# A decoder layer on 8 cores: order of POOL's row requests, the queue of half a weight unit, and the engine of one rounding

## The chip, the cores and the metric

The kernel runs on the 8 cores of one Trainium2 chip. Every core computes its own 128 of the 1024 tokens; nothing is exchanged between cores, but every core needs keys and values of all tokens, so each one loads all the weights. The metric is the device time in microseconds of the slowest core.

## The reference, cut to what is computed

```python
def reference(x, p, ...):                 # x: (1, 1024, 1024)
    h = x
    z = rmsnorm(h, mix_pre_norm) @ w_in   # q, k, v, f_logit, g
    log_f = log_sigmoid(f_logit + b_forget)
    att = fox_attention(q, k, v, log_f)   # 8 heads of 64; score + c[t] - c[s], c = cumsum(log_f), causal
    gm = chunked_spatial_gating(g, gm_w_s, gm_b_s, gm_v_norm)
    g_att, g_gm = split(mix_out_norm)
    mixed = concat(rmsnorm(att, g_att), rmsnorm(gm, g_gm))
    h = h + rmsnorm(mixed @ w_out, mix_post_norm)
    a, b = split(rmsnorm(h, ffn_pre_norm) @ w_ffn_in)
    h = h + rmsnorm((silu(a) * b) @ w_ffn_out, ffn_post_norm)
    e = rmsnorm(p @ w_ple, ple_norm)
    return h + sigmoid(rmsnorm(h) @ w_ple_gate) * e
```

The forget gate's cumulative sum makes one row of 1024 numbers a head. It is added to the scores of all 128 queries: that is the bias row below.

## The kernel before, in words

**Products.** Each fp32 operand is split in a high part (rounded to fp32r) and a low part (the rest), and each product is three: high by high, low by high, high by low (lines 423, 424, 425, `products`). ScalarE makes the high parts (`high_parts`, lines 790 and 793), VectorE the low parts (`low_parts`, lines 1082 and 1087), POOL the low parts of five units (line 401). The semaphores `high_made` and `split_made` count them.

**Loads.** The weights come as 104 units of 128x1024 fp32, with the eight transposed blocks of x in between at the start (`STREAM`). SyncE asks for them in that order (`load`, line 312), each into a raw slot, once the unit that was there before has been split. The very first x block and the first weight unit are cut in halves of 512 columns: `head` holds the first four token groups of the x block with the gate's weights (line 315), its other half follows (line 316); ScalarE's own queue asks for both halves of the first weight unit (lines 759 and 760).

**Start.** TensorE warms up on 45 small products, then `first_keys` (line 516) makes six products of the first halves: high by high for two banks, then, behind `first_split`, the weights' low part, then x's low part. ScalarE's `first_highs` rounds x half, weights half, x half, weights half (lines 773, 777), VectorE's `first_lows` follows in the same order (lines 1058, 1062). Then the keys of all tokens, forget gates, values, and the core's own queries and gMLP rows.

**Attention.** For each head TensorE makes the scores (`scores`, lines 590 to 594), VectorE adds the bias row, scales and takes the extreme (`score`, line 1226), ScalarE exponentiates (line 902), TensorE turns the probabilities (`turn_probs`, line 606), ScalarE and VectorE move them out (lines 909, 1235), TensorE multiplies them by the values (`attend`, line 615). In head step 3 VectorE also multiplies the gMLP rows by `gain_mix` (line 1257, `gm_ready`), behind its sixth score step and the low part of one W_out unit; in step 4 TensorE turns these rows (`turn`, line 621), and their first product with W_out stands ahead of the last head (`one_unit`, line 423 on `gm_t`).

**POOL's queue.** Bias rows and gains reach the 128 partitions by broadcast requests (`row`, line 332, 512 KB each). There are eight bias rows and five buffers for them. POOL works through a list in program order:

```python
for hd in range(HEADS):
    if hd == len(bias):
        pool.wait_ge(unit_used, V_DONE)
        pool.dma_start(p_raw[:, :, :], p_t).then_inc(p_in, 16)
        pool.wait_ge(split_made, LAST_IN_X + 1)
        row(gain_mix, gains[G_MIX:G_MIX + 1, :], gain_mix_in)
    if hd >= len(bias):
        pool.wait_ge(scored, hd - len(bias) + 1)
    row(bias[hd % len(bias)], c_scratch[hd:hd + 1, :], bias_in[hd % len(bias)])
```

`scored` counts VectorE's score steps: the sixth row goes into the buffer that the first step frees. `LAST_IN_X` is the place in `STREAM` of the last unit whose raw slot lies in the space of x; `gain_mix` lies there too, so its row may come only when VectorE has split that unit (line 1087 on `raw_x`).

Behind the attention come W_out, the residual, the feed-forward part in 11 chunks (units 30 to 95), and the gate.

Of the kernel before, what the change touches and what calls it, by code (L numbers as in the profile page):

```python
# [27 lines left out]
P = 128  # L28
# [4 lines left out]
BANK = 512  # L33
UNIT = 1024
# [68 lines left out]
RAW = raw_slots()  # L103
LAST_IN_X = max(i for i, (slot, _, _) in enumerate(RAW) if X_SLOT <= slot < KEY_SLOT)
# [14 lines left out]
def build_trunk(nc, x_t, x, x_head, weights, b_forget, p_t, ws_t, reach, gains, gm_gain,  # L119
# [10 lines left out]
    w_split = [place(f"w_split{s}", [2, UNIT], fp32r, 8 * s) for s in range(SPLIT_SLOTS)]  # L130
# [8 lines left out]
    xs = place("xs", [CHUNKS, 2, KT, P], fp32r, 96)  # L139
# [8 lines left out]
    gain_mix = place("gain_mix", [D_MODEL], fp32, 136)  # L148
# [63 lines left out]
    def sem(name):  # L212
        return nc.alloc_semaphore(name)

    raw_in = [sem(f"raw_in{s}") for s in range(SLOTS)]
    first_in = [sem(f"first_in{i}") for i in range(2)]
    first_high, first_split = sem("first_high"), sem("first_split")
    high_made, split_made, pool_split, unit_used = (sem(n) for n in ("high_made", "split_made", "pool_split", "unit_used"))
    bf_in, ws_in, keep_in, penalty_in, gain_gm_in, p_in = (
        sem(n) for n in ("bf_in", "ws_in", "keep_in", "penalty_in", "gain_gm_in", "p_in"))  # L220
# [74 lines left out]
    with block:  # L295

        @block.sync
        def _(sp):
            def load(i):
                kind, n = STREAM[i]  # L300
                slot, _, before = RAW[i]
                if kind == "x":
                    pass
                elif before is not None:
                    sp.wait_ge(split_made, before + 1)
                elif slot >= VALUE_SLOT:
                    sp.wait_ge(pv_done, HEADS)
                elif slot >= KEY_SLOT:
                    sp.wait_ge(scores_done, slot - KEY_SLOT + 1)
                elif slot >= X_SLOT:  # L310
                    sp.wait_ge(unit_used, U_V + (slot - X_SLOT) // 2 + 1)
                sp.dma_start(raw[slot], as_slot(slot, x_t[n] if kind == "x" else weights[n])).then_inc(raw_in[slot], 16)


            sp.dma_start(head[:, :], x_head).then_inc(first_in[0], 16)
            sp.dma_start(raw[RAW[0][0]][:, BANK:UNIT], x_t[0][:, BANK:UNIT]).then_inc(raw_in[RAW[0][0]], 16)
            for i in range(2, AT["w", U_V + 4]):
                load(i)
            sp.dma_start(x_own[:, :], x[:, :]).then_inc(x_own_in, 16)
            for i in range(AT["w", U_V + 4], len(STREAM)):  # L320
                load(i)
            for c in range(2):
                if c == 0:
                    sp.wait_ge(first_row_ready, 1)
                sp.wait_ge(row_ready, (1, len(DVE_PARTS))[c])
                sp.dma_start(out[:, c * BANK:(c + 1) * BANK], y[:, c * BANK:(c + 1) * BANK]).then_inc(stored, 16)
            sp.wait_ge(stored, 32)

        @block.gpsimd
        def _(pool):  # L330
            def row(dst, src, done):
                pool.dma_start(dst[:, :], src.partition_broadcast(P)).then_inc(done, 16)
# [37 lines left out]
            for hd in range(HEADS):  # L370
                if hd == len(bias):

                    pool.wait_ge(unit_used, V_DONE)
                    pool.dma_start(p_raw[:, :, :], p_t).then_inc(p_in, 16)

                    pool.wait_ge(split_made, LAST_IN_X + 1)
                    row(gain_mix, gains[G_MIX:G_MIX + 1, :], gain_mix_in)
                if hd >= len(bias):
                    pool.wait_ge(scored, hd - len(bias) + 1)
                row(bias[hd % len(bias)], c_scratch[hd:hd + 1, :], bias_in[hd % len(bias)])  # L380
            row(gain_post, gains[G_POST:G_POST + 1, :], gain_post_in)
            row(gain_ffn, gains[G_FFN:G_FFN + 1, :], gain_ffn_in)
            pool.wait_ge(unit_used, U_GU + 4)
# [37 lines left out]
        def _(pe):  # L421
# [85 lines left out]
            def first_keys():  # L507

                w, tok = w_split[0], slice(0, 4)
                pe.wait_ge(first_high, 2)  # L510
                for part in range(3):
                    if part == 1:
                        pe.wait_ge(first_split, 2)
                    for b in (0, 2):
                        at = b // 2 * P
                        nc.tensor.matmul(ps[:, b, :].rearrange("p (c t) -> p c t", c=4),
                                         w[:, (0, 1, 0)[part], at:at + P], xs[:, tok, (0, 0, 1)[part], 0, :],
                                         start=part == 0, stop=False)

            for k in range(KT):  # L520
# [235 lines left out]
        def _(act):  # L756
            step = Steps(act, act_step)
            first_unit = raw[RAW[1][0]]
            act.dma_start(first_unit[:, 0:BANK], weights[0][:, 0:BANK]).then_inc(first_in[1], 16)
            act.dma_start(first_unit[:, BANK:UNIT], weights[0][:, BANK:UNIT]).then_inc(raw_in[RAW[1][0]], 16)  # L760

            act.wait_ge(consts_made, 5)
            step(act.activation(stat["gm"][0], eps[:, 0:1], ACT.Sqrt))
# [2 lines left out]
            def first_highs():  # L766

                for half in range(2):
                    cols_ = slice(half * BANK, (half + 1) * BANK)
                    for i in range(2):  # L770
                        act.wait_ge(first_in[i] if half == 0 else raw_in[RAW[i][0]], 16)
                        if i == 0:
                            ins = act.activation(xs[:, 4 * half:4 * half + 4, 0, 0, :],
                                                 first_tokens(half).rearrange("p (c t) -> p c t", t=P),
                                                 ACT.Copy, scale=cols[:, 0:1])
                        else:
                            ins = act.activation(w_split[0][:, 0, cols_], raw[RAW[1][0]][:, cols_], ACT.Copy)
                        ins.then_inc(first_high if half == 0 else high_made, 1)
# [266 lines left out]
        def _(dve):  # L1045
# [2 lines left out]

            def first_lows():

                for half in range(2):
                    cols_ = slice(half * BANK, (half + 1) * BANK)
                    for i in range(2):
                        dve.wait_ge(*((first_high, i + 1) if half == 0 else (high_made, i + 1)))
                        first_unit = raw[RAW[1][0]]
                        if i == 0:
                            at = slice(4 * half, 4 * half + 4)
                            ins = dve.scalar_tensor_tensor(
                                out=xs[:, at, 1, 0, :], in0=first_tokens(half).rearrange("p (c t) -> p c t", t=P),
                                scalar=cols[:, 0:1], in1=xs[:, at, 0, 0, :].bitcast(fp32), op0=ALU.mult, op1=ALU.subtract)  # L1060
                        else:
                            ins = dve.tensor_tensor(w_split[0][:, 1, cols_], first_unit[:, cols_],
                                                    w_split[0][:, 0, cols_].bitcast(fp32), ALU.subtract)
                        ins.then_inc(first_split if half == 0 else split_made, 1)
# [402 lines left out]
```

## Time and profile before

| | |
|---|---|
| median of 3 runs (lowest to highest) | 309.33 us (309.08 to 310.62) |
| the profiled execution: time, span of its slowest core | 309.42 us, 307.2 us |
| spans of the 8 cores | 299.3 to 307.2 us |
| PE, DVE, ACT, POOL busy on core 0 | 92%, 72%, 65%, 13% of the span |
| chain that ended last, by engine | PE 76%, DVE 9%, DMA 5%, ACT 4%, issue 3%, POOL 1% |
| the chain's largest DMA pieces | `bias<-c_scratch` 3%, `head<-x_head` 2% |
| bytes moved, mean rate | 67.89 MB, 221 GB/s |

PE is TensorE, DVE VectorE, ACT ScalarE, SP SyncE; "ACTq" or "SPq" is that engine's queue. A line number is one of the kernel before, and can be that of a helper that serves many tiles, so a row is known by its tile. In a timeline, what stands in brackets is how long the engine was idle before the row, and what ended that. The chain of waits gives what lies on the path at the end, the busy shares what each engine did in sum; a stage is read from the timeline of its own stretch.

### The profile page before, as it was taken

Reading aid. Unit: us, or ns where it says so; the run is one execution under the profiler, and the core shown is the slowest. Engines: PE = TensorE matmul, PEld = TensorE weight load, DVE = VectorE, ACT = ScalarE, POOL = GpSimd, SP = SyncE. Lnnn points to the kernel's source line nnn. Section 1 sums busy time; section 2 is a strip of 40 time slices with the busy share of each in tenths; the row PEclk is TensorE's granted clock in tenths of the full one; section 3 lists DMA queues with packets and bytes.
Section 4 is the critical chain, followed back from the end, with each engine's and each line's share of the span. In section 5 each row is a group of like instructions: output and inputs, shape, how many; then the busy total and the mean of one; then the engine's idle time right before and its main releaser. Section 6 shows DMA issues by size and latency. Waiting matters only on the chain.

```text
span 307.2 us, 3854 instructions; the slowest of 8 cores (299.3 to 307.2 us)
## 1 busy us (share of the span) xinstructions
PE 283.9 (92%) x1427; PEld 231.0 (75%) x1427; DVE 221.1 (72%) x248; ACT 201.1 (65%) x265; POOL 38.8 (13%) x46
## 2 busy tenths in 40 slices
PE   6899999999999999999399947889999999999994
PEld 5577788888888888889299735568887888888674
DVE  0889519937530059884575798889998999998885
ACT  2968316644512589965273943798889888888892
POOL 3120200000040000004044093300000000000042
PEclk9799999999999999999779995999999999999999
DMA  6999400042159996106967999999999999999201
GB/s 156 325 307 340 152 2 0 1 138 87 52 147 231 287 284 235 70 0 106 264 247 243 291 301 349 330 354 343 332 314 327 337 356 336 326 316 367 119 1 68
DMA packets 24514, 67.89 MB, mean 221 GB/s; under 512 B 2232, under 2 KB 8376, under 8 KB 24496
## 3 DMA queue, kind: packets, MB, share of 16 engines
q1 hardware_dynamic: 21936, 59.29, 59.1%
q0 software_dynamic: 2272, 7.83, 9.2%
q10 hardware_dynamic: 288, 0.52, 0.7%
q8 instruction: 11, 0.18, 0.2%
q14 instruction: 7, 0.06, 0.1%
HBM read 67.08 MB, written 0.56 MB: 220 GB/s over the span
## 4 chain that ended last, share of the span: by engine, by line
PE 76%; DVE 9%; DMA 5%; ACT 4%; issue 3%; POOL 1%; DVEq 0%; ACTq 0%
PE ps L423 22%; PE ps L425 21%; PE ps L424 21%; DMA bias<-c_scratch 3%; PE ps L615 2%; DMA head<-x_head 2%; ACT w_split L793 2%; DVE y_both L1307 2%; DVE w_split L1087 2%; PE ps L606 1%; DVE y_both L1293 1%; PE ps L475 1%; PE ps L473 1%; DVE h L1320 1%; POOL w_split L401 1%
## 5 line engine op out<-in xcount | busy, mean ns | idle before, releaser
L1087 DVE TENSOR_TENSOR w_split<-raw_late,w_split 128x1024 fp32r<-128x1024 f32 x55 | 65.6, 1221 | 5.4 <-ACT w_split L793 3.2
L1087 DVE TENSOR_TENSOR w_split<-raw,w_split 128x1024 fp32r<-128x1024 f32 x37 | 46.9, 1279 | 30.7 <-ACT w_split L793 30.2
L793 ACT ACTIVATE w_split<-raw_late 128x1024 fp32r<-128x1024 f32 x60 | 62.3, 1058 | 4.1 <-PE ps L425 4.1
L793 ACT ACTIVATE w_split<-raw 128x1024 fp32r<-128x1024 f32 x37 | 38.9, 1058 | 24.0 <-PE ps L425 22.1
L423 PE MATMUL ps<-w_split,h_t 128*128 128x512 f32 (+1 forms) x112 | 44.5, 398 | 1.9 <-POOL w_split L401 1.2
L425 PE MATMUL ps<-w_split,h_t 128*128 128x512 f32 (+1 forms) x112 | 42.6, 381 | 0.0
L424 PE MATMUL ps<-w_split,h_t 128*128 128x512 f32 (+1 forms) x112 | 42.5, 379 | 0.0
L423 PE MATMUL ps<-w_split,xs 128*128 128x512 f32 x88 | 34.4, 390 | 0.0
L425 PE MATMUL ps<-w_split,xs 128*128 128x512 f32 x88 | 34.3, 389 | 0.0
L424 PE MATMUL ps<-w_split,xs 128*128 128x512 f32 x88 | 34.2, 389 | 0.0
L401 POOL TENSOR_TENSOR w_split<-raw_late,w_split 128x1024 fp32r<-128x1024 f32 x5 | 13.3, 2661 | 114.8 <-ACT w_split L793 114.8
L423 PEld LDWEIGHTS ps<-w_split,h_t 128*128 128x128 f32 x112 | 21.4, 191 | 7.9 <-issue 1.7
L423 PE MATMUL ps<-xs,w_split 128*128 128x512 f32 x62 | 25.0, 403 | 0.0
L424 PE MATMUL ps<-xs,w_split 128*128 128x512 f32 x62 | 24.7, 398 | 0.0
L425 PE MATMUL ps<-xs,w_split 128*128 128x512 f32 x62 | 24.6, 397 | 0.0
L425 PEld LDWEIGHTS ps<-w_split,h_t 128*128 128x128 f32 x112 | 21.4, 191 | 4.2
L424 PEld LDWEIGHTS ps<-w_split,h_t 128*128 128x128 f32 x112 | 21.4, 191 | 3.2
L425 PEld LDWEIGHTS ps<-w_split,xs 128*128 128x128 f32 x88 | 16.5, 188 | 3.5
L423 PEld LDWEIGHTS ps<-w_split,xs 128*128 128x128 f32 x88 | 16.5, 188 | 3.4
L424 PEld LDWEIGHTS ps<-w_split,xs 128*128 128x128 f32 x88 | 16.5, 188 | 3.3
L902 ACT ACTIVATE probs<-probs,neg_max 128x1024 f32<-128x1024 f32 x8 | 9.2, 1151 | 12.9 <-DVE neg_max L1226 12.9
L423 PE MATMUL ps<-w_split,hid_t 128*128 128x512 f32 x44 | 17.3, 394 | 0.0
(212 smaller groups left out, 506.9 us busy)
## 6 DMA issues: line engine op xcount, KB each, us to landing
raw_late<-weights SPq DMA_DIRECT2D x60, 512.0 KB, 12.5
raw<-weights SPq DMA_DIRECT2D x37, 512.0 KB, 11.1
bias<-c_scratch POOLq DMA_DIRECT2D x8, 512.0 KB, 13.1
raw_late<-x_t SPq DMA_DIRECT2D x7, 512.0 KB, 13.0
raw_x<-weights SPq DMA_DIRECT2D x6, 512.0 KB, 14.1
raw<-weights ACTq DMA_DIRECT2D x2, 256.0 KB, 6.8
ws<-ws_t POOLq DMA_DIRECT2D x1, 512.0 KB, 8.3
x_own<-x SPq DMA_DIRECT2D x1, 512.0 KB, 6.8
```

Source lines behind the costliest of these rows:

```text
L401: pool.tensor_tensor(w[:, 1, :], raw[RAW[AT["w", u]][0]], w[:, 0, :].bitcast(fp32), ALU.subtract).then_inc(pool_split, 1)
L423: nc.tensor.matmul(bank, a_high, b_high, start=first, stop=False)
L424: nc.tensor.matmul(bank, a_low, b_high, start=False, stop=False)
L425: return nc.tensor.matmul(bank, a_high, b_low, start=False, stop=last)
L473: nc.tensor.matmul(rows[0:LOW_AT + HEADS], wf_split[:, k, :], xs[:, tok, 0, k, :], start=k == 0, stop=False, skip_group_check=True)
L475: mm = nc.tensor.matmul(rows[0:HEADS], wf_split[:, k, 0:HEADS], xs[:, tok, 1, k, :], start=False, stop=k == KT - 1, skip_group_check=True)
L606: mm = nc.tensor.transpose(ps[:, 4 + half, kb % 4 * P:(kb % 4 + 1) * P], probs[hd % 3][:, kb * P:(kb + 1) * P], ident[:, :])
L615: mm = nc.tensor.matmul(ps[:, 6, ch], probs_t[hd % 2][:, kb, :], values_sb[:, kb, ch], start=kb == 0, stop=kb == CHUNKS - 1)
L793: ins = act.activation(as_slot(slot, w_split[n % SPLIT_SLOTS][:, 0, :]), raw[slot], ACT.Copy)
L902: act.activation(probs[hd % 3][:, :], probs[hd % 3][:, :], ACT.Exp, scale=-1.0, bias=neg_max[:, hd:hd + 1], accum_out=row_sum[:, hd:hd + 1 ...
L1087: ins = dve.tensor_tensor(as_slot(slot, w[:, 1, :]), raw[slot], as_slot(slot, w[:, 0, :].bitcast(fp32)), ALU.subtract)
L1307: dve.scalar_tensor_tensor(out=dst[:, quarter], in0=rows[:, quarter], scalar=scale[:, 0:1], in1=residual[:, quarter], op0=ALU.mult, op1=AL ...
```

## The change

Three edits. POOL asks for `gain_mix`, with its wait, behind the last bias row and no longer ahead of the sixth. The second half of the first weight unit is asked by SyncE, third in its queue, and no longer by ScalarE. The high part of that unit's first half is made by VectorE with a copy (`first_w_high` tells TensorE and VectorE itself), ScalarE leaves it out; and TensorE's six first products come in the order high by high, high weights by low x, low weights by high x, each pair behind its own count of `first_split`.

```diff
--- before.py
+++ after.py
@@ -214,7 +214,7 @@
 
     raw_in = [sem(f"raw_in{s}") for s in range(SLOTS)]
     first_in = [sem(f"first_in{i}") for i in range(2)]
-    first_high, first_split = sem("first_high"), sem("first_split")
+    first_high, first_w_high, first_split = sem("first_high"), sem("first_w_high"), sem("first_split")
     high_made, split_made, pool_split, unit_used = (sem(n) for n in ("high_made", "split_made", "pool_split", "unit_used"))
     bf_in, ws_in, keep_in, penalty_in, gain_gm_in, p_in = (
         sem(n) for n in ("bf_in", "ws_in", "keep_in", "penalty_in", "gain_gm_in", "p_in"))
@@ -314,6 +314,7 @@
 
             sp.dma_start(head[:, :], x_head).then_inc(first_in[0], 16)
             sp.dma_start(raw[RAW[0][0]][:, BANK:UNIT], x_t[0][:, BANK:UNIT]).then_inc(raw_in[RAW[0][0]], 16)
+            sp.dma_start(raw[RAW[1][0]][:, BANK:UNIT], weights[0][:, BANK:UNIT]).then_inc(raw_in[RAW[1][0]], 16)
             for i in range(2, AT["w", U_V + 4]):
                 load(i)
             sp.dma_start(x_own[:, :], x[:, :]).then_inc(x_own_in, 16)
@@ -372,12 +373,11 @@
 
                     pool.wait_ge(unit_used, V_DONE)
                     pool.dma_start(p_raw[:, :, :], p_t).then_inc(p_in, 16)
-
-                    pool.wait_ge(split_made, LAST_IN_X + 1)
-                    row(gain_mix, gains[G_MIX:G_MIX + 1, :], gain_mix_in)
                 if hd >= len(bias):
                     pool.wait_ge(scored, hd - len(bias) + 1)
                 row(bias[hd % len(bias)], c_scratch[hd:hd + 1, :], bias_in[hd % len(bias)])
+            pool.wait_ge(split_made, LAST_IN_X + 1)
+            row(gain_mix, gains[G_MIX:G_MIX + 1, :], gain_mix_in)
             row(gain_post, gains[G_POST:G_POST + 1, :], gain_post_in)
             row(gain_ffn, gains[G_FFN:G_FFN + 1, :], gain_ffn_in)
             pool.wait_ge(unit_used, U_GU + 4)
@@ -507,14 +507,15 @@
             def first_keys():
 
                 w, tok = w_split[0], slice(0, 4)
-                pe.wait_ge(first_high, 2)
+                pe.wait_ge(first_high, 1)
+                pe.wait_ge(first_w_high, 1)
                 for part in range(3):
-                    if part == 1:
-                        pe.wait_ge(first_split, 2)
+                    if part > 0:
+                        pe.wait_ge(first_split, part)
                     for b in (0, 2):
                         at = b // 2 * P
                         nc.tensor.matmul(ps[:, b, :].rearrange("p (c t) -> p c t", c=4),
-                                         w[:, (0, 1, 0)[part], at:at + P], xs[:, tok, (0, 0, 1)[part], 0, :],
+                                         w[:, (0, 0, 1)[part], at:at + P], xs[:, tok, (0, 1, 0)[part], 0, :],
                                          start=part == 0, stop=False)
 
             for k in range(KT):
@@ -757,7 +758,6 @@
             step = Steps(act, act_step)
             first_unit = raw[RAW[1][0]]
             act.dma_start(first_unit[:, 0:BANK], weights[0][:, 0:BANK]).then_inc(first_in[1], 16)
-            act.dma_start(first_unit[:, BANK:UNIT], weights[0][:, BANK:UNIT]).then_inc(raw_in[RAW[1][0]], 16)
 
             act.wait_ge(consts_made, 5)
             step(act.activation(stat["gm"][0], eps[:, 0:1], ACT.Sqrt))
@@ -767,8 +767,8 @@
 
                 for half in range(2):
                     cols_ = slice(half * BANK, (half + 1) * BANK)
-                    for i in range(2):
-                        act.wait_ge(first_in[i] if half == 0 else raw_in[RAW[i][0]], 16)
+                    for i in range(1 if half == 0 else 2):
+                        act.wait_ge(first_in[0] if half == 0 else raw_in[RAW[i][0]], 16)
                         if i == 0:
                             ins = act.activation(xs[:, 4 * half:4 * half + 4, 0, 0, :],
                                                  first_tokens(half).rearrange("p (c t) -> p c t", t=P),
@@ -1048,10 +1048,15 @@
 
             def first_lows():
 
+                dve.wait_ge(first_in[1], 16)
+                dve.tensor_copy(w_split[0][:, 0, 0:BANK], raw[RAW[1][0]][:, 0:BANK]).then_inc(first_w_high, 1)
                 for half in range(2):
                     cols_ = slice(half * BANK, (half + 1) * BANK)
                     for i in range(2):
-                        dve.wait_ge(*((first_high, i + 1) if half == 0 else (high_made, i + 1)))
+                        if half == 0:
+                            dve.wait_ge((first_high, first_w_high)[i], 1)
+                        else:
+                            dve.wait_ge(high_made, i + 1)
                         first_unit = raw[RAW[1][0]]
                         if i == 0:
                             at = slice(4 * half, 4 * half + 4)
```

POOL's queue in the attention. Before (`bias_91` to `bias_95` are the five buffers):

```order
L332 DMA bias_95<-c_scratch 128x1024
L374 DMA p_raw<-p_t 128x256
L332 DMA gain_mix<-gains 128x1024
L332 DMA bias_91<-c_scratch 128x1024
L332 DMA bias_92<-c_scratch 128x1024
L332 DMA bias_93<-c_scratch 128x1024
L332 DMA gain_post<-gains 128x1024
L332 DMA gain_ffn<-gains 128x1024
L332 DMA gain_ffn_post<-gains 128x1024
```

and changed:

```order
L333 DMA bias_95<-c_scratch 128x1024
L375 DMA p_raw<-p_t 128x256
L333 DMA bias_91<-c_scratch 128x1024
L333 DMA bias_92<-c_scratch 128x1024
L333 DMA bias_93<-c_scratch 128x1024
L333 DMA gain_mix<-gains 128x1024
L333 DMA gain_post<-gains 128x1024
L333 DMA gain_ffn<-gains 128x1024
L333 DMA gain_ffn_post<-gains 128x1024
```

The row of gain_mix has moved behind three bias rows; the rest stands as it stood.

VectorE's first instructions, before (`w_split_49` holds both parts of the first weight unit, `raw_53` its raw form, `raw_late_57` the second half of x):

```order
L1058 SCALAR_TENSOR_TENSOR xs<-head,xs 128x4x128
L1062 TENSOR_TENSOR w_split_49<-raw_53,w_split_49 128x512
L1058 SCALAR_TENSOR_TENSOR xs<-raw_late_57,head,xs 128x4x128
L1062 TENSOR_TENSOR w_split_49<-raw_53,w_split_49 128x512
L1082 SCALAR_TENSOR_TENSOR xs<-raw_late_58,head,xs 128x8x128
L1082 SCALAR_TENSOR_TENSOR xs<-raw_late_59,head,xs 128x8x128
```

and changed:

```order
L1052 CAST w_split_49<-raw_53 128x512
L1063 SCALAR_TENSOR_TENSOR xs<-head,xs 128x4x128
L1067 TENSOR_TENSOR w_split_49<-raw_53,w_split_49 128x512
L1063 SCALAR_TENSOR_TENSOR xs<-raw_late_57,head,xs 128x4x128
L1067 TENSOR_TENSOR w_split_49<-raw_53,w_split_49 128x512
L1087 SCALAR_TENSOR_TENSOR xs<-raw_late_58,head,xs 128x8x128
L1087 SCALAR_TENSOR_TENSOR xs<-raw_late_59,head,xs 128x8x128
```

One copy (`CAST`) is new ahead of the first low part of x.

ScalarE's first instructions, before:

```order
L759 DMA raw_53<-weights 128x512
L760 DMA raw_53<-weights 128x512
L763 ACT_TABLE_LOAD
L763 ACTIVATE stats<-eps 128x1
L773 ACTIVATE xs<-head 128x4x128
L777 ACTIVATE w_split_49<-raw_53 128x512
L773 ACTIVATE xs<-raw_late_57,head 128x4x128
L777 ACTIVATE w_split_49<-raw_53 128x512
```

and changed:

```order
L760 DMA raw_53<-weights 128x512
L763 ACT_TABLE_LOAD
L763 ACTIVATE stats<-eps 128x1
L773 ACTIVATE xs<-head 128x4x128
L773 ACTIVATE xs<-raw_late_57,head 128x4x128
L777 ACTIVATE w_split_49<-raw_53 128x512
L817 ACTIVATE wf_split<-head 128x8x8
```

One request and one of the two roundings of `w_split_49` are gone from ScalarE; the request stands on SyncE's queue, between the second half of x and the second x block.

## Rows read from the trace of the kernel before

**Rows 1.** Span and mean granted clock of each core.

```profile
core 0: 307.2 us, clock 0.972
...
core 5: 305.9 us, clock 0.982
```

**Rows 2.** List of waits, core 0: in total, times, longest.

```profile
DVE probs L1226 <- DMA bias<-c_scratch: 7.9, 1, 7.9
```

**Rows 3.** Timeline of POOL, core 0: start, duration, instruction, [idle before <-releaser].

```profile
138.16 0.53 POOL L332 DMA_DIRECT2D gain_mix<-gains  x1 [28.28 <-DVE w_split L1087]
138.68 0.53 POOL L332 DMA_DIRECT2D bias<-c_scratch  x1
```

**Rows 4.** Timeline of VectorE, core 0, attention.

```profile
127.50 1.22 DVE L1226 CUSTOM_DVE_ANT_0 probs<-ps,bias 128x1024 f32<-128x1024 f32 x1
...
149.22 1.22 DVE L1226 CUSTOM_DVE_ANT_0 probs<-ps,bias 128x1024 f32<-128x1024 f32 x1 [7.88 <-DMA bias<-c_scratch]
...
151.51 0.69 DVE L1257 TENSOR_TENSOR gv<-gm,gain_mix 128x512 f32<-128x512 f32 x1
```

**Rows 5.** Timeline of TensorE, core 0: turn of the gMLP rows, first W_out product.

```profile
152.25 1.11 PE L621 MATMUL ps<-ident,gv 128*128 128x128 f32 x4 [5.32 <-DVE gv L1257]
...
161.10 0.48 PE L423 MATMUL ps<-w_split,gm_t 128*128 128x512 f32 x1
```

**Rows 6.** Windows, core 0: us, busy PE, PEld, DVE, ACT, POOL, PEclk, DMA share, GB/s.

```profile
127.00:141.30 14.30, 14.30 (x107) 12.35 (x107) 12.30 (x19) 11.44 (x19) 3.14 (x7) 1.00 0.02 7
149.20:162.00 12.80, 9.75 (x61) 8.94 (x62) 10.88 (x13) 8.50 (x14) 3.81 (x2) 0.73 0.71 245
202.00:285.00 83.00, 83.00 (x374) 67.62 (x373) 77.41 (x81) 70.15 (x84) 0.00 (x0) 1.00 1.01 337
```

**Rows 7.** Timeline of TensorE, the same two places, core 1, then core 5.

```profile
147.12 0.66 PE L621 MATMUL ps<-ident,gv 128*128 128x128 f32 x4 [1.80 <-DVE gv L1257]
...
154.14 0.48 PE L423 MATMUL ps<-w_split,gm_t 128*128 128x512 f32 x1
...
151.91 1.11 PE L621 MATMUL ps<-ident,gv 128*128 128x128 f32 x4 [3.63 <-DVE gv L1257]
...
160.20 0.48 PE L423 MATMUL ps<-w_split,gm_t 128*128 128x512 f32 x1
```

**Rows 8.** DMA requests of POOL, core 0: size, us to landing; last the first five bias rows.

```profile
gain_mix<-gains POOLq DMA_DIRECT2D x1, 512.0 KB, 6.2
...
gain_post<-gains POOLq DMA_DIRECT2D x1, 512.0 KB, 15.3
...
DMA to landing us min/median/max: 10.0/13.1/16.7
```

**Rows 9.** Timelines of ScalarE, VectorE, TensorE, core 5, start.

```profile
7.68 0.72 ACT L773 ACTIVATE xs<-head 128x512 fp32r<-128x512 f32 x1 [4.44 <-DMA head<-x_head]
...
10.37 0.68 DVE L1062 TENSOR_TENSOR w_split<-raw,w_split 128x512 fp32r<-128x512 f32 x1
...
8.97 2.94 PE L516 MATMUL ps<-xs,w_split 128*128 128x512 f32 x6 [1.56 <-ACT w_split L777]
11.71 0.63 PE L423 MATMUL ps<-xs,w_split 128*128 128x512 f32 x1
```

**Rows 10.** ScalarE's requests and landing, core 5; x_t blocks requested from 1.6 us, core 0.

```profile
0.82 0.42 ACTq L759 DMA_DIRECT2D raw<-weights  x1
1.26 0.45 ACTq L760 DMA_DIRECT2D raw<-weights  x1
...
raw<-weights ACTq DMA_DIRECT2D x1, 256.0 KB, 7.0
...
raw_late<-x_t SPq DMA_DIRECT2D x2, 512.0 KB, 8.8
```

**Rows 11.** Windows, core 5, keys.

```profile
14.00:38.00 24.00, 24.00 (x104) 16.75 (x103) 18.26 (x16) 14.42 (x15) 3.27 (x5) 1.00 0.84 269
```

**Rows 12.** Windows, core 1, feed-forward part.

```profile
202.00:285.00 83.00, 82.30 (x396) 66.69 (x395) 76.17 (x86) 69.59 (x88) 0.00 (x0) 1.00 0.94 311
```

## The prediction

> **What bounds the kernel now.** I read the spans of the cores first: core 0 ends last with 307.2 us, core 5 follows with 305.9 [rows 1]. The profiled execution took 309.42 us, so 2.22 us lie around the slowest span; the median of the runs shown, 309.33, is 0.09 below it. Next comes the list of waits. The reader should see one that stands out in the attention part: VectorE sits 7.9 us until a bias row lands [rows 2]. POOL's timeline says why the row is late: the request for gain_mix waits 28.28 us for the end of one of VectorE's low parts and leaves at 138.16; the sixth bias row, free to go long before, stands behind it and leaves at 138.68 [rows 3]. VectorE's timeline gives the rest: the first score step starts at 127.50 and takes 1.22, so the buffer which the sixth row goes into is free at 128.7; the step that needs the row starts at 149.22 after 7.88 us of idleness, so VectorE was ready at 141.34 [rows 4]. TensorE's timeline says what of this is on the path: it works until 146.93 (152.25 less 5.32), then idles until VectorE has made the gained gMLP rows [rows 5]. The windows give a second loss behind the first: between 149.2 and 162 us core 0 has a granted clock of 0.73, so part of the stretch at 1.2 GHz in place of 2.4, where it had 1.00 before; the fall follows the idle 5.32 us [rows 6]. From the turn of the gMLP rows to the first W_out product core 0 needs 8.85 us (152.25 to 161.10), core 5 8.29 (151.91 to 160.20), but core 1, which idled only 1.80, needs 7.02 (147.12 to 154.14) [rows 5, 7].
>
> **Part one, the order of POOL's rows.** Nothing is added: gain_mix is asked behind bias rows six to eight, instead of ahead of them. Each request holds POOL about 0.53 us [rows 3]. The sixth row now waits for the first score step only, so it leaves at about 128.8; the seventh and eighth follow the second and third steps. In that time the DMA engines are nearly empty: from 127 to 141.3 their busy share is 0.02 [rows 6]. How long a row lands under just these conditions no row shows. The bounds are 6.2 us (gain_mix, asked into empty engines) and 16.7 us (the slowest of the first five, asked together among weight loads) [rows 8]. I take 6.2, since the emptiness is what it shares with this case: the row lands at 135.0, 6.3 us before 141.34. The 7.88 us on VectorE go.
>
> What is late next? gain_mix is. Its own condition comes true at 138.16 as before; the eighth bias row needs the third score step, which VectorE makes ahead of the low part that gain_mix waits for, so it is asked first. With 6.2 us gain_mix lands at 144.36. VectorE's new order: score step and low part from 141.34 to 143.63 (2.29, as from 149.22 to 151.51), then the product with gain_mix at 144.36, ready at 145.05 (0.69) [rows 4]. So VectorE waits 0.7 us, but TensorE comes for it at 146.93 only. The row may take 8.0 us before TensorE feels it. Behind gain_mix now stand gain_post and gain_ffn, whose products are first read behind all of the attention, and three bias rows no longer stand ahead of those two: no cost.
>
> On core 0 this takes away 5.32 us of idle time and, as the engine no longer idles ahead of that stretch, 8.85 - 7.02 = 1.83 us of slow clock: 7.15 us, 307.2 to 300.05. On core 5: 3.63 + (8.29 - 7.02) = 4.90 us, 305.9 to 301.0. Core 5 becomes the slowest, and only its share counts. That VectorE and ScalarE can keep the 7.02 is my choice; core 1 kept it while its row came late.
>
> **Parts two and three, the start.** On core 5 ScalarE makes the high part of x from 7.68 to 8.40, then that of the weights; TensorE starts at 8.97 [rows 9]. Now VectorE copies the weights. They are requested at 0.82 and land 7.0 us later, at 7.82 [rows 10]. The trace has no such copy. Bounds: near 0, and 0.68 us, VectorE's subtraction on the same 128x512 [rows 9]; I take 0.68, the nearest row. It ends at 8.50, about with ScalarE's x at 8.40, and TensorE starts there, 0.47 earlier. Its six products take 2.74 us (8.97 to 11.71), so the next group starts at 11.24. The new order of the terms helps: the products with x's low part need only VectorE's first subtraction, so four are ready ahead of the weights' low part, where two were. VectorE's chain, which ended at 11.05 (10.37 + 0.68), moves by less than 0.1 [rows 9] and stays ahead of 11.24. Gain on core 5: 0.47.
>
> The weights' second half moves from ScalarE's queue to third place on SyncE's, and pushes each later load back by one request, 0.45 us [rows 10]. TensorE is busy for 24.00 of the 24 us from 14 to 38 [rows 11], so I cost this at nothing; without that cover it would be 0.45. The half itself must land by about 9.7, as VectorE takes it at 10.37 and ScalarE needs some 0.7 for its high part before [rows 9]. When it lands from SyncE's third place, requested at about 1.7 (1.26 + 0.45), no row shows. Bounds: no later than now, and 8.8 us, the median of the second and third token blocks, of twice its bytes, asked from that place on core 0 [rows 10]: 10.5, 0.8 too late. I take the middle, 9.6: no loss.
>
> The Trainium skill (Trainium Kernel Development and Optimization, Key Constraints) says that transfers of SyncE, ScalarE and POOL share 16 DMA engines and interleave, and that a second issuing engine saves only issue time; by that the half would land just one request later, and the sum would stay. By the 8.8 us alone the forecast would be 0.8 higher.
>
> Sum: 305.9 - 4.90 - 0.47 = 300.5 on core 5, plus 2.22: **302.7 us**, 2.2% faster. Its own range is 301.0 (slow clock in the start goes too, or the stretch takes less than 7.02) to 304.
>
> **The rivals.** *A row is still late.* If the sixth row takes 16.7 us, it lands at 145.5; VectorE then has the gained rows 2.98 us later (2.29 + 0.69), at 148.5, TensorE idles 1.6 us and may lose up to 1.83 to the clock: of core 0's 7.15 us between 3.7 and 5.6 are left: 303.8 to 305.7. The same comes of a gain_mix that takes 10.5 (the row asked next after it left at 138.68 and let VectorE go at 149.22): ready at 149.4, 2.5 us of idleness. Against both: the empty engines.
>
> *The gain is given back in the feed-forward part.* Core 0 moves 337 GB/s from 202 to 285 us with full DMA engines, core 1, seven us ahead, 311 at 0.94 [rows 6, 12]. If two cores in step get only the mean of this, 324, core 0's 28.0 MB take 86.3 us in place of 83: +3.3, 306.0. Against it: TensorE is busy for 83.00 of these 83 us, so no load ends last there.
>
> *gain_mix becomes the wait, and a longer one: slower.* It now stands last of four. Where gain_post stood in a train behind four rows, it landed after 15.3 us [rows 8]. At that price gain_mix lands at 153.46 and the gained rows are ready at 154.2, against 152.2 now: +2.0, 311.4. Slower begins at a landing of 13.3 us. For it: its place in the queue. Against it: the three rows ahead leave over some 5 us, one score step each, and not at once. The Trainium skill (SBUF — State Buffer, the box on the "DVE blocks DMA" trap) holds that a copy between fp32 tiles on VectorE locks POOL out of writing descriptors; its figures are 0.62 us for a POOL transfer alone and 3.1 beside a copy, by which a row would slip an estimated 2.5 us. The trace has POOL's requests at 0.53 us each while VectorE worked [rows 3].
>
> *The change does not do it:* some other wait on POOL holds the sixth row as long. In POOL's new order only the wait for a score stands ahead of it; 309.4.
>
> **How the numbers follow.** Forecast 0.80, a row still late 0.10, given back 0.05, slower 0.03, nothing 0.02. About 0.5% is what a measurement of this kernel can tell from no change. The first three are faster by more: 0.95; same 0.02; slower 0.03. The range 301.0 to 305.5 holds the forecast and most of the late rows; the rest, some 0.13, is left out.
>
> **What would show it.** Right: the list of waits has no wait of VectorE for a bias row and 0 to 1 us for gain_mix; TensorE comes to the turn of the gMLP rows without idling; the granted clock there is 1.00; from the turn to W_out it is near 7.0 us on every core; a core that starts late ends last, near 300.5. TensorE's first real product comes 0.8 us after ScalarE starts on x, not 1.3. Wrong: TensorE idles over 1 us ahead of the turn; ScalarE waits for raw weights after 200 us; or core 1 gains much more or less than its 1.80 us and the start's share.

## The result

| | before | changed |
|---|---|---|
| median, lowest, highest | 309.34, 309.08, 310.62 us (4 runs) | 301.57, 300.68, 303.42 us (4 runs) |
| profiled execution: time, slowest span | 309.42, 307.2 us | 303.42, 301.2 us |
| ratio, 95% interval | | 0.9746 (0.9698 to 0.9794) |

The kernel is 2.5% faster, 7.8 us between the medians; 302.7 us was forecast. The profiled execution of the changed kernel is its slowest of the four. In some executions, whatever the kernel, the cores of one die (0 to 3 or 4 to 7) are granted less clock than the others and the time is longer; ratios and intervals leave these out, and the set of e5 to e8 has none, as nearly all of its executions were such.

Of the cores' view after the change four cores (span, mean granted clock); [rows 1] has cores 0 and 5 of before:

```profile
core 0: 299.7 us, clock 0.983
...
core 3: 301.2 us, clock 0.983
core 4: 297.4 us, clock 0.988
core 5: 298.3 us, clock 0.988
```

Core 0 has lost 7.5 us, core 5 7.6, and all cores but 0 and 3 end between 297.4 and 298.5 us. The core that ends last is one that the prediction did not have: core 3.

POOL's timeline on core 0 after the change, to be held against [rows 3]:

```profile
129.14 0.53 POOL L333 DMA_DIRECT2D bias<-c_scratch  x1 [19.13 <-DVE neg_max L1231]
130.28 0.53 POOL L333 DMA_DIRECT2D bias<-c_scratch  x1 [0.62 <-DVE neg_max L1231]
134.06 0.53 POOL L333 DMA_DIRECT2D bias<-c_scratch  x1 [3.25 <-DVE neg_max L1231]
138.26 0.53 POOL L333 DMA_DIRECT2D gain_mix<-gains  x1 [3.67 <-DVE w_split L1092]
```

The sixth row leaves at 129.14 and no longer at 138.68, right behind the first score step; the seventh and the eighth follow one score step each, and gain_mix leaves at 138.26, 0.1 us later than it did. Its condition was the last to come true here too.

The DMA view's requests: the eighth bias row and gain_mix on core 0, and gain_mix on core 5 (size, us to landing); [rows 8] answers:

```profile
bias<-c_scratch POOLq DMA_DIRECT2D x1, 512.0 KB, 4.1
...
gain_mix<-gains POOLq DMA_DIRECT2D x1, 512.0 KB, 6.4
...
gain_mix<-gains POOLq DMA_DIRECT2D x1, 512.0 KB, 6.8
```

VectorE's timeline on core 0, as [rows 4]:

```profile
127.61 1.23 DVE L1231 CUSTOM_DVE_ANT_0 probs<-ps,bias 128x1024 f32<-128x1024 f32 x1
...
141.81 1.22 DVE L1231 CUSTOM_DVE_ANT_0 probs<-ps,bias 128x1024 f32<-128x1024 f32 x1 [0.37 <-PE ps L595]
...
144.75 0.69 DVE L1262 TENSOR_TENSOR gv<-gm,gain_mix 128x512 f32<-128x512 f32 x1 [0.32 <-DMA gain_mix<-gains]
```

The wait for a bias row is gone. Before the score step that needs the sixth row VectorE now waits 0.37 us for TensorE's scores, so TensorE sets the pace there. The wait for gain_mix that was foreseen is there, 0.32 us. TensorE's timeline and the windows of core 0, as [rows 5] and [rows 6]:

```profile
146.87 0.61 PE L622 MATMUL ps<-ident,gv 128*128 128x128 f32 x4
...
153.55 0.47 PE L423 MATMUL ps<-w_split,gm_t 128*128 128x512 f32 x1
```

```profile
141.30:149.20 7.90, 7.90 (x64) 7.19 (x64) 5.26 (x9) 5.77 (x12) 0.00 (x0) 1.00 1.00 288
149.20:162.00 12.80, 12.80 (x98) 11.99 (x97) 8.39 (x12) 6.96 (x10) 6.97 (x4) 1.00 0.66 213
202.00:285.00 83.00, 82.29 (x395) 66.74 (x394) 76.22 (x86) 69.64 (x89) 0.12 (x1) 1.00 0.94 317
```

The turn of the gMLP rows has no idle time in brackets any more, W_out's first product comes 6.68 us behind it, and the granted clock is 1.00 where it was 0.73. This is the same on all eight cores: turn 19.26 to 19.27 us behind the first score step, W_out 6.68 behind the turn.

The start of core 5, ScalarE, VectorE and TensorE, as [rows 9]:

```profile
7.16 0.72 ACT L773 ACTIVATE xs<-head 128x512 fp32r<-128x512 f32 x1 [4.42 <-DMA head<-x_head]
...
7.30 0.43 DVE L1052 CAST w_split<-raw 128x512 fp32r<-128x512 f32 x1 [7.30 <-DMA raw<-weights]
...
9.85 0.81 DVE L1067 TENSOR_TENSOR w_split<-raw,w_split 128x512 fp32r<-128x512 f32 x1
...
7.93 2.12 PE L517 MATMUL ps<-xs,w_split 128*128 128x512 f32 x6 [0.52 <-ACT xs L773]
10.80 0.47 PE L423 MATMUL ps<-xs,w_split 128*128 128x512 f32 x1 [0.74 <-DVE w_split L1067]
```

VectorE's copy takes 0.43 us and is done before ScalarE's x. TensorE starts 0.77 us after ScalarE's x step begins, where it took 1.29, and the seventh product comes at 3.64, where it took 4.03.

Core 3 has a loss of its own, in ScalarE's and TensorE's timeline and in a window over it:

```profile
13.03 1.15 ACT L790 ACTIVATE xs<-raw_late,head 128x1024 fp32r<-128x1024 f32 x1 [1.97 <-DMA raw_late<-x_t]
...
17.92 0.56 PE L423 MATMUL ps<-xs,w_split 128*128 128x512 f32 x1 [2.59 <-DVE w_split L1092]
```

```profile
14.00:20.00 6.00, 3.41 (x12) 2.04 (x11) 5.78 (x5) 6.00 (x8) 0.00 (x0) 0.85 0.99 289
```

An x block lands late: it is asked at 2.7 us, as on every core, but takes 10.3 us to land, where the other seven cores have 7.9 to 9.8, and ScalarE waits 1.97 us for it. TensorE uses up its lead and idles 2.59 us ahead of 17.92, and from there some 3.3 us run at half clock (0.85 in the window, which ends ahead of the last of it). That core began early and still ends last, at 301.2.

### The profile page after: what moved, and what is told of

Read it like the earlier page. It is cut to its first block, busy times and chain, and to the rows that moved or that the text cites. A ratio compares the mean times of both kernels' runs of the same rounds, so it can differ in the third digit from the quotient of the medians.

```text
span 301.2 us, 3855 instructions; the slowest of 8 cores (297.4 to 301.2 us)
## 1 busy us (share of the span) xinstructions
PE 282.2 (94%) x1427; PEld 230.1 (76%) x1427; DVE 219.6 (73%) x249; ACT 200.0 (66%) x264; POOL 38.4 (13%) x46
## 4 chain that ended last, share of the span: by engine, by line
PE 80%; DVE 8%; ACT 4%; DMA 3%; issue 2%; POOL 1%; SPq 1%; ACTq 0%; DVEq 0%
PE ps L423 22%; PE ps L425 22%; PE ps L424 22%; PE ps L616 5%; DMA raw_late<-x_t 3%; PE ps L607 2%; ACT w_split L793 2%; DVE y_both L1312 2%; DVE w_split L1092 2%; DVE y_both L1298 1%; PE ps L595 1%; PE ps L591 1%; POOL w_split L401 1%; PE ps L475 1%; PE ps L473 1%
## 5 line engine op out<-in xcount | busy, mean ns | idle before, releaser
L1092 DVE TENSOR_TENSOR w_split<-raw,w_split 128x1024 fp32r<-128x1024 f32 x37 | 45.3, 1235 | 29.7 <-ACT w_split L793 29.2
L401 POOL TENSOR_TENSOR w_split<-raw_late,w_split 128x1024 fp32r<-128x1024 f32 x5 | 13.3, 2662 | 115.5 <-ACT w_split L793 115.5
L423 PEld LDWEIGHTS ps<-w_split,xs 128*128 128x128 f32 x88 | 16.5, 188 | 3.4
L424 PEld LDWEIGHTS ps<-w_split,xs 128*128 128x128 f32 x88 | 16.5, 188 | 3.4
L425 PEld LDWEIGHTS ps<-w_split,xs 128*128 128x128 f32 x88 | 16.5, 188 | 3.4
L423 PE MATMUL ps<-w_split,hid_t 128*128 128x512 f32 x44 | 17.3, 393 | 0.0
L425 PE MATMUL ps<-w_split,hid_t 128*128 128x512 f32 x44 | 17.2, 390 | 0.0
## 6 DMA issues: line engine op xcount, KB each, us to landing
bias<-c_scratch POOLq DMA_DIRECT2D x8, 512.0 KB, 11.1
```

Source lines behind the costliest of these rows:

```text
L401: pool.tensor_tensor(w[:, 1, :], raw[RAW[AT["w", u]][0]], w[:, 0, :].bitcast(fp32), ALU.subtract).then_inc(pool_split, 1)
L423: nc.tensor.matmul(bank, a_high, b_high, start=first, stop=False)
L424: nc.tensor.matmul(bank, a_low, b_high, start=False, stop=False)
L425: return nc.tensor.matmul(bank, a_high, b_low, start=False, stop=last)
L1092: ins = dve.tensor_tensor(as_slot(slot, w[:, 1, :]), raw[slot], as_slot(slot, w[:, 0, :].bitcast(fp32)), ALU.subtract)
```

## The experiments

Each edit is against the changed kernel, if nothing else is said. The first four ran on one chip, where the kernel before took 310.27 us.

**Part one alone, and parts two and three alone.** e1 is the kernel before with only this:

```diff
-                    pool.wait_ge(split_made, LAST_IN_X + 1)
-                    row(gain_mix, gains[G_MIX:G_MIX + 1, :], gain_mix_in)
...
+            pool.wait_ge(split_made, LAST_IN_X + 1)
+            row(gain_mix, gains[G_MIX:G_MIX + 1, :], gain_mix_in)
             row(gain_post, gains[G_POST:G_POST + 1, :], gain_post_in)
```

> The kernel before with POOL's new order of rows alone; the start as before. Theory (the rows carry the gain, the start is small): TensorE reaches the turn of the gMLP rows without idling and needs about 6.7 us from there to the first W_out product, on every core; time 302 to 303 us, ratio to before 0.977 to 0.982. Rival (the start carries a good part): over 304.5 us, ratio above 0.985.

e2 is the changed kernel with the same lines the other way round:

> The changed kernel with POOL's old order of rows; only the start differs from before. Theory: the wait for the sixth bias row is back with 4 to 8 us on VectorE and 1 to 5 on TensorE, so 308.8 to 309.5 us, ratio 0.998 to 1.000. Rival (the start carries a good part): under 307.5 us. A second rival, that the start's later loads cost something by themselves: above 309.8.

e1 took 303.04 us, ratio 0.9766 (0.9742 to 0.9791); TensorE did not idle ahead of the turn on any core and needed 6.68 us from there. e2 took 309.34 us, ratio 0.9970 (0.9954 to 0.9987). So the rows carry 7.2 us and the start 0.9 (0.4 to 1.4). The theory stands; both ratios lie a hair below the ranges given for them, and the start was worth a little more than the theory gave it. In e2 the wait is back on every core, 4.5 to 8.2 us on VectorE and 2.0 to 5.6 on TensorE; VectorE of core 7, which ended last:

```profile
149.14 1.22 DVE L1232 CUSTOM_DVE_ANT_0 probs<-ps,bias 128x1024 f32<-128x1024 f32 x1 [8.15 <-DMA bias<-c_scratch]
```

Behind it that core needs 9.50 us from the turn to W_out in place of 6.68: the slow clock is back with the idle time.

e1 shows something else too. ScalarE's wait, in the list of waits from 186 to 300 us, on core 6, its slowest core:

```profile
ACT w_split L792 <- DMA raw_late<-weights: 1.5, 1, 1.5
```

A weight unit of the feed-forward part lands late. The kernel before has no such wait on any core. From the first W_out product to the output request core 6 takes 143.3 us, six of the other seven 141.9 to 142.2, and core 0, which waits 1.0 us for such a unit, 142.5.

**The weights' second half back on ScalarE's queue.**

```diff
-            sp.dma_start(raw[RAW[1][0]][:, BANK:UNIT], weights[0][:, BANK:UNIT]).then_inc(raw_in[RAW[1][0]], 16)
...
+            act.dma_start(first_unit[:, BANK:UNIT], weights[0][:, BANK:UNIT]).then_inc(raw_in[RAW[1][0]], 16)
```

> The changed kernel with the weights' second half asked by ScalarE again (part two undone). Theory (pushing every load back by one request costs nothing): the same as the changed kernel within 0.3%, 301 to 302.5 us; from ScalarE's first x step to the seventh real product 3.65 us as in the changed kernel. Rival (the push made core 3's third x block 2 us late and its gap on TensorE): no core with such a gap in any round, slowest spans 298 to 299 every time, about 301.0 us.

302.86 us, ratio 0.9759 (0.9735 to 0.9784). Neither reading is confirmed in full. The queue costs or gives nothing that can be told in the time: e3's interval holds the ratio of the changed kernel, and the seventh product comes after 3.65 us on most cores, as there. On the spot the moved request does cost something: in the changed kernel ScalarE waits 0.4 to 0.9 us for the weights' second half on the early cores 1, 3, 4 and 6, and on no core of e3 or of the kernel before; of these cores only core 3 ended late. No core had a gap as long as core 3's in the profiled execution of e3, but core 4, an early one, stands 1.47 us at the same place, with the old queue; the slowest spans were 300.4 to 301.1 in four of its five executions, not 298 to 299. What sets them in the profiled one is late weight loads. Core 5, list of waits from 200 us:

```profile
ACT w_split L793 <- DMA raw_late<-weights: 2.8, 4, 1.1
```

Cores 1, 5 and 7, the ones that started late, need 142.8 to 143.5 us from W_out to the output, the others 141.6 to 142.2. So part of the gain can be given back in the feed-forward part, by at most 1.4 us in place of the rival's 3.3, in e1 and e3; in the changed kernel's profiled execution no core waits so. That cores in step are the reason, as the rival has it, no run shows.

**The sixth row late, all else as changed.**

```diff
+                if hd == len(bias):
+                    pool.wait_ge(split_made, LAST_IN_X + 1)
                 if hd >= len(bias):
                     pool.wait_ge(scored, hd - len(bias) + 1)
```

> The changed kernel with the sixth bias row held by gain_mix's condition (leaves at about 138.2 us), gain_mix still behind the eighth. Theory (what cost time was the row's late departure, and the slow clock follows the idle time): the row leaves at 138.2 and lands after 6.2, so VectorE idles about 3 us, not 4 to 8, but gain_mix now is fourth of a train and lands after 10 or more: the turn waits 1 to 5 us on TensorE, slow clock shows behind it on cores that idle over some 2 us, 304 to 308 us. Rival (the train behind gain_mix, not the late departure, was the cost): TensorE idles under 0.5 us, 302.5 us or less.

314.25 us, ratio 1.0123 (1.0091 to 1.0155): slower than before (the interval lies above 1), and beyond what was expected. The requests of core 3 and where they end:

```profile
bias<-c_scratch POOLq DMA_DIRECT2D x3, 512.0 KB, 8.5
gain_mix<-gains POOLq DMA_DIRECT2D x1, 512.0 KB, 18.1
```

```profile
145.05 1.22 DVE L1233 CUSTOM_DVE_ANT_0 probs<-ps,bias 128x1024 f32<-128x1024 f32 x1 [4.44 <-DMA bias<-c_scratch]
...
157.17 0.69 DVE L1264 TENSOR_TENSOR gv<-gm,gain_mix 128x512 f32<-128x512 f32 x1 [9.75 <-DMA gain_mix<-gains]
...
157.91 0.48 PE L624 MATMUL ps<-ident,gv 128*128 128x128 f32 x1 [11.71 <-DVE gv L1264]
```

The sixth row's late departure costs VectorE 4.44 us here and 0.84 to 4.47 over the eight cores, where some 3 were expected. In the kernel before, where the row left as late but right behind gain_mix, it was 3.8 to 7.9: there the row took 10.5 us to land on core 0 (138.68 to 149.22), so the old wait was late departure and slow landing together. But gain_mix, asked behind three bias rows within 1.6 us, lands 18.1 us after its request, VectorE waits 9.75 us for it and TensorE 11.71; on the eight cores it lands after 12.1 to 18.1 us and TensorE idles 5.7 to 11.7, where 1 to 5 were expected. The three bias rows themselves took 8.5 in the median. So gain_mix is cheap ahead of the train and dear behind it, and the order after is good only because the bias rows leave one by one, before gain_mix is asked.

**gain_mix third, behind two rows that nobody is waiting for.**

```diff
             pool.wait_ge(split_made, LAST_IN_X + 1)
-            row(gain_mix, gains[G_MIX:G_MIX + 1, :], gain_mix_in)
             row(gain_post, gains[G_POST:G_POST + 1, :], gain_post_in)
             row(gain_ffn, gains[G_FFN:G_FFN + 1, :], gain_ffn_in)
+            row(gain_mix, gains[G_MIX:G_MIX + 1, :], gain_mix_in)
```

It ran twice, in a set of four and again in a second set, with the changed kernel (e8, then e9), the kernel without part three (e7, then e10) and one with a wait less at the start (e6, then e11). Both sets ran on chips where no core had a mean granted clock above 0.942 in any execution, also with the kernel before, which took 325 us there. So each set is compared within itself; the first has no intervals, and nothing is concluded from it alone.

> The changed kernel itself, beside the others of this set on one chip. Theory: 301 to 302.5 us, from ScalarE's first x step to the gate logits (f_low) 29.2 to 29.5 us on cores that start late; at most a single core with a gap in the keys.

> The changed kernel with gain_mix asked behind gain_post and gain_ffn, all three after the same wait. Theory (a row in a train lands some 1 to 2 us after the one ahead, and there are 8.0 us before TensorE feels it): lands after 8 to 11 us, TensorE idles 0 to 3 us ahead of the turn, on the slowest cores 1 to 3 us and up to 1.8 more to the slow clock: 302 to 306 us. Rival (rows in a train overlap fully, the place costs nothing): as e8_after_again within 0.3 us.

First set: e8 316.46 us, e5 324.42, 8.0 more. Second set:

> The changed kernel itself, beside the next three on one chip, as the set before was disturbed in nearly every run. Theory: 301 to 302.5 us, from ScalarE's first x step to f_low 29.2 to 29.5 us on cores that start late.

> The changed kernel with gain_mix asked behind gain_post and gain_ffn. After the disturbed set, where gain_mix landed late on every core: TensorE idles 1 to 7 us ahead of the turn and slow clock follows on the cores that idle longest, 304 to 309 us. Rival (place in a train costs nothing where nothing else disturbs): within 0.3 us of e9_after_third.

e9 took 316.19 us, ratio 0.9732 (0.9705 to 0.9758), the same gain as on the faster chip; the 301 to 302.5 us and the 29.2 to 29.5 to f_low were expected for the full clock and both missed (30.6 to 31.6 to f_low). e12 took 323.96 us, ratio 0.9948 (0.9923 to 0.9973). Two rows ahead of it cost 7.8 us, nearly the whole gain. Core 7 of e12, its requests and the turn, then VectorE on core 2:

```profile
gain_post<-gains POOLq DMA_DIRECT2D x1, 512.0 KB, 5.1
gain_ffn<-gains POOLq DMA_DIRECT2D x1, 512.0 KB, 7.5
gain_mix<-gains POOLq DMA_DIRECT2D x1, 512.0 KB, 10.8
```

```profile
153.88 1.11 PE L622 MATMUL ps<-ident,gv 128*128 128x128 f32 x4 [4.58 <-DVE gv L1262]
```

```profile
150.69 1.73 DVE L1262 TENSOR_TENSOR gv<-gm,gain_mix 128x512 f32<-128x512 f32 x1 [3.35 <-DMA gain_mix<-gains]
```

On the eight cores gain_mix lands after 8.4 to 11.1 us, TensorE idles 2.5 to 4.6, and from the turn to W_out it needs 7.0 to 9.6 us. The product with gain_mix takes 0.82 to 2.08 us on the eight cores, where it took 0.69 in the changed kernel; why is open. The rival, that place in a train is free, falls. The theory's mechanism holds; the 8.0 us of the first set are more than its range allowed, the 7.8 of the second at its upper end. The two terms, idle time and slower stretch behind it, come to at most 7.3 us on one core of e12, and I have not traced the rest.

**Part three undone, the queue as changed** (ScalarE rounds both halves, the six products in the old order).

> The changed kernel with part three undone: ScalarE rounds both halves and the six products come in the old order; rows and the second half's queue as changed. Theory (the copy and the order of terms give 0.3 to 0.6 us, the queue nothing): 0.3 to 0.6 us above e8_after_again, first product 1.3 us after ScalarE's x step, not 0.78. Rival (the queue move is what helps the start): within 0.2 us of e8_after_again.

> The changed kernel with part three undone (ScalarE rounds both halves, old order of terms). Theory (the copy and the order of terms give 0.3 to 0.6 us, the queue nothing): 0.3 to 0.6 us above e9_after_third. Rival (the queue move is what helps the start): within 0.2 us of it.

First set: 316.58 against 316.46 us. Second: 316.74 against 316.19, ratio 0.9738 (0.9716 to 0.9760) against 0.9732 (0.9705 to 0.9758). The medians differ by 0.1 and 0.55 us, the intervals overlap almost wholly: the size of part three alone is not settled. What it does on the spot is: first product 1.29 to 1.30 us after ScalarE's x step on the late cores in e10, 0.78 in e9; seventh 3.65 to 4.04 against 3.65.

**One wait less at the start.** The k = 0 products of the second token half read nothing of the weights' second half, but wait for its low part.

```diff
-                keys_of(k, unit_ready(U_K + k // 2), (1, 3) if k == 0 else K_PASSES[0])
+                keys_of(k, w_split[0] if k == 0 else unit_ready(U_K + k // 2), (1, 3) if k == 0 else K_PASSES[0])
```

> The changed kernel, where the k = 0 key products of the second token half wait for x's low part only, since they read none of the weights' second half (a wait one count lower). Theory (VectorE's chain of four subtractions bounds the start at 3.65 us after ScalarE's x step): the seventh product 0.6 to 0.7 us earlier, 0.4 to 0.7 us less in all. Rival (the next x block or the gate's weights bound it at once): no change within 0.2 us.

> The changed kernel with the k = 0 key products of the second token half waiting for x's low part only. Theory (VectorE's chain bounds the start): the seventh product 0.6 to 0.7 us earlier, 0.4 to 0.7 us less than e9_after_third. Rival (the next x block or the gate's weights bound the start at once): within 0.2 us of it.

First set: 317.77 us against e8's 316.46. Second: 316.22 against 316.19. TensorE on core 1, e11, then e9:

```profile
9.60 0.50 PE L423 MATMUL ps<-xs,w_split 128*128 128x512 f32 x1
...
16.64 0.47 PE L423 MATMUL ps<-xs,w_split 128*128 128x512 f32 x1 [0.63 <-DVE w_split L1092]
```

```profile
10.89 0.47 PE L423 MATMUL ps<-xs,w_split 128*128 128x512 f32 x1 [0.74 <-DVE w_split L1067]
```

The seventh product does come 0.81 us earlier (2.83 us after ScalarE's x step, not 3.64; the other 0.48 between the two rows is x, which came earlier in e11). But the products with k = 2 need VectorE's low part of the second weight unit, which ends at 16.5 (16.7 in e9); TensorE now stands 0.63 us ahead of it, and e9 has no such wait there. From the seventh product to the gate logits core 1 takes 28.49 us in place of 27.95. The theory fell: the start is bounded by VectorE's low parts further on, and of the 0.81 us 0.54 are lost again by the gate logits. The rest does not show in the time.

## Why the prediction came out as it did

**The wait and its cause: right.** The sixth row left behind the first score step (129.14; 128.8 was said), VectorE's 7.88 us went, TensorE's 5.32 went with them, and e1 and e2 put the gain on the rows.

**The landing time: taken too long.** 6.2 us was taken for a row in empty engines; bias rows six to eight took 3.8 to 5.3 us on the eight cores of the profiled execution (3.6 to 6.7 over all runs with this order). It changed nothing, with 6 us to spare.

**What is late next: right.** gain_mix lands after 4.3 to 6.8 us, VectorE waits up to 0.7, TensorE not at all. Of the 8.0 us up to 6.8 are used. e12 is beyond the edge: there gain_mix is asked two requests of some 0.5 us later and takes at least 8.4 us, 9.4 together, and TensorE idles 2.5 us or more: 1.4 over the 8.0, and on that core (core 2) 1.04 more because VectorE's product takes 1.73 us and not 0.69.

**The clock: right in kind, short by 0.34 us.** The stretch behind the turn takes 6.68 us, not 7.02. Core 1 of before, from which the 7.02 came, was granted 1.00 in it, so its extra 0.34 us is no slow clock; its second row of turned probabilities takes 1.33 us where the changed kernel has 1.04. The idle time does not fix the clock's price: cores 3 and 7 of before idled 1.87 and 1.76 us, as core 1 did with 1.80, and had 0.83 of the clock and 8.06 and 8.08 us. Term by term for core 0: 24.75 - 19.26 = 5.5 us ahead of the turn and 8.85 - 6.68 = 2.2 behind it, 7.7 where 7.15 was the sum; it gave a little back elsewhere.

**The start: right in kind.** Forecast 0.47 us on core 5; 0.9 (0.4 to 1.4) by e2's ratio. The first product comes 0.5 us earlier, the seventh 0.4. The copy costs 0.43, where 0.68 had been taken. The weights' second half lands 5.5 to 7.3 us after 1.73, so by 7.2 to 9.0; 9.6 had been taken. A second gain on core 5 was left out of the sum and named only as a way to 301.0: before, eight products from 11.71 on took 0.63 us each, at half clock, and in the changed kernel none does. Of the 1.65 us by which core 5's stretch from x to the gate logits is shorter, 0.39 are the earlier seventh product and 1.26 this. It does not come with the change on every core: core 0 of the changed kernel still has three such products, and core 6 of before had none.

**The later loads at no cost: the step that failed.** TensorE was said to be busy throughout from 14 us, so that a load 0.45 us later would be covered. On core 3 of the profiled execution it was not: 2.6 us of idle time and a half clock for 3.3 us, and with it core 3 set the time of that execution. The cover had been read from core 5, a core that starts late [rows 11]; on cores 1 and 7 of before, which start early, TensorE already stood 0.97 and 0.50 us for VectorE's low part near 16 us. The late block had 10.3 us to landing; e1 and e3, with the old queue, have 10.3, 10.4 and 10.8 too, on cores that start late and feel it less. A landing as slow as this thus came with either queue. What the moved request adds for certain is that the block is asked 0.46 us later; whether it had more part in the gap stays open. The gap was seen once; the other three runs of the changed kernel have slowest spans of 298.5 to 299.9, and the profiled executions of e2, e9 and e10, with the same queue, show no gap of that size (1.55 us on core 7 of e9 is the longest).

**Which core ends last: wrong.** Core 5 was named at 300.5 and ended at 298.3. It was to gain 5.4 us and gained 7.6: 5.4 in the attention where 4.9 was said, 1.65 from x to the gate logits where 0.47 was said, and 0.5 because its x landed earlier. A late start belongs to an execution, not to a core. The forecast of the time, 1.1 us above the median, rests in part on luck: the core that it was worked out for gained 2.2 us more than the sum, and another core set the time of the profiled execution.

**The rivals.** The late row did not come. Giving back in the feed-forward part came in e1 and e3, with at most 1.4 us of the 3.3. The slower case was not met, but its mechanism is real: e4 is it, with gain_mix after 12.1 to 18.1 us where 13.3 was named as the point of no return and 15.3 as the price.

## What to carry to other kernels

Look in a queue of requests for one that waits on something late and stands ahead of one that is long free to go; asking in the order in which the conditions come true cost nothing here. Then ask how the remaining requests bunch: three rows ahead of a needed one were free when they left one by one, and when they left together, and late, TensorE stood 5.7 to 11.7 us. And price a stall on TensorE with the slow clock behind it: here 5.3 us of idleness brought another 2.2.

## What the runs showed of the hardware

- POOL's broadcast rows of 512 KB, asked 1.1 and 3.8 us apart, landed after 3.8 to 5.3 us in the changed kernel's profiled execution. Asked 0.5 us apart, with weight loads beside them, three landed after 5.1, 7.5 and 10.8 us (core 7 of e12), and the fourth behind three bias rows after 18.1 (core 3 of e4). POOL was held for 0.53 us by each, however long it took to land.
- On two chips no core had a mean granted clock above 0.942 in any execution, where the first chips gave up to 0.989; the change gave the same ratio on one of them, 0.9732 against 0.9746.
- An idle time of 2.5 us ahead of the turn was followed by 7.02 us at a granted clock of 1.00 on core 2 and by 9.45 at 0.70 on core 1 of the same execution of e12. The length of the idle time alone does not say how much slow clock follows.
